# Weight loads ahead of the stage's other transfers, the head quotient taken in SBUF, and sigmoid written with tanh

## What was changed

It has three parts.

1. On SyncE's queue `load(c)` comes first, and the other transfers of job c-3's steps (instead of job c-2's) come after it. Some of the transfers move to other steps: the past rows' registers and log forget values from step 36 to 33, the first keys to 35 and 38, the first values from 44 to 42, later keys one step earlier, later values one step earlier; the mLSTM state from r = 21 to 20 with two semaphores for its halves, its stores one step earlier. The turning of x starts at step 119 instead of 116.
2. ScalarE copies a head's numerator from PSUM to SBUF. TensorE's next head waits for that copy and for VectorE's last read of bank 7; the quotient is multiplied in SBUF.
3. Each sigmoid is half of one plus tanh of half the argument: `Tanh` with scale 0.5 on ScalarE (biases halved once at the start), and (t + 1) times the other factor in one VectorE instruction in place of the plain product. The halves are folded into the gain columns, the split of `merged`, the FFN product and the last residual addition.

The addresses of the local tiles (`OFF`) are new throughout, `mixA` has one slot instead of two, a few semaphores are joined, and the clearing of `gbias` goes from VectorE to GpSimd.

```diff
-XT0 = 116
+XT0 = 119
...
             def past_rows_in():
-                sp.wait_ge(pages_in, 16)
+                sp.wait_ge(past_in, 32)
...
+            def first_keys():
                 sp.wait_ge(qblk_ready, AH + 1)
                 sp.wait_ge(scores_done, 4 * AH)
-                for b2 in range(2):
-                    page_rows("cache_k", kp[b2], kp_in[b2], b2)
+                page_rows("cache_k", kp[0], kp_in[0], 0)
...
-                if step == 36:
+                if step == 33:
                     past_rows_in()
-                if step == SAMPLE0 + 3:
+                if step == 35:
+                    first_keys()
+                if step == 38:
+                    page_rows("cache_k", kp[1], kp_in[1], 1)
+                if step == SAMPLE0 + 1:
                     sp.wait_ge(pv_done, 4 * AH)
                     for b2 in range(2):
                         page_rows("cache_v", vp[:, b2], vp_in[b2], b2)
...
-                    if q % 8 == 2:
+                    if q % 8 == 1:
...
-                    if q % 8 == 4:
+                    if q % 8 == 3:
...
-                if q % 8 == 0 and 8 <= q < 32:
-                    p = q // 8
+                if q % 8 == 7 and 0 <= q < 24:
+                    p = q // 8 + 1
...
-                if r == 21:
+                if r == 20:
...
-                if 25 <= r < 33:
-                    b = r - 25
+                if 24 <= r < 32:
+                    b = r - 24
...
-                if step == XT0 - 2:
+                if step == 112:
...
             for c in range(NJ):
-
-                for step in STEP_OF.get(c - 2, ()):
+                load(c)
+
+                for step in STEP_OF.get(c - 3, ()):
                     before(step)
-                load(c)
...
-                    biased(c, sig_o[:, i, :], BO + i, ACT.Sigmoid)
+                    biased(c, sig_o[:, i, :], BO + i, ACT.Tanh, 0.5)
...
+                h, rest = divmod(r - 10, 3)
+                if rest == 0 and 0 <= h < MH:
+                    act.wait_ge(mpv_done, 4 * (h + 1))
+                    act.activation(h_t[:, h, 0:TP], psum[:, 6, :], ACT.Copy).then_inc(num_out, 1)
...
                     if h and j == 0:
-                        pe.wait_ge(h_ready, h)
+                        pe.wait_ge(num_out, h)
+                        pe.wait_ge(den_out, h)
...
-                link(dve.tensor_tensor(e, psum[:, 7, :], e, ALU.max))
+                dve.tensor_tensor(e, psum[:, 7, :], e, ALU.max).then_inc(den_out, 1)
+                dve.wait_ge(den_out, h + 1)
                 link(dve.reciprocal(e, e))
-                dve.tensor_tensor(h_t[:, h, 0:TP], psum[:, 6, :], e, ALU.mult).then_inc(h_ready, 1)
+                dve.wait_ge(num_out, h + 1)
+                link(dve.tensor_tensor(h_t[:, h, 0:TP], h_t[:, h, 0:TP], e, ALU.mult))
...
-                    dve.tensor_tensor(halves(dst), acc(c % 2), halves(gate), ALU.mult).then_inc(psum_free[c % 2], 1)
+                    dve.scalar_tensor_tensor(halves(dst), halves(gate), 1.0, acc(c % 2), ALU.add, ALU.mult).then_inc(psum_free[c % 2], 1)
```

More of the change, by code:

```diff
@@ L148 @@
 OFF = {
[L149 to L163, removed]
@@ new lines @@
+    "a_last": 2304, "a_last_t": 2336, "decay": 6976, "h_t": 13120, "hs_s": 11584, "c_st": 22432, "c_t": 38816,
+    "k_own": 118976, "n0": 106688, "cp_st": 108736, "np_st": 0, "qn": 56480, "num": 57504, "den": 86976,
+    "sig_o": 127168, "ym_hi": 2368, "mg_hi": 59584, "xs2": 24384, "xT": 117952, "sq": 47424, "hn": 12224,
+    "f_rows": 106688, "f_cols": 2304, "f_last": 10624, "hid_hi": 24384, "hid_lo": 72864, "u_f": 52032, "y_f": 0,
+    "s_f": 3712, "p_rows": 16832, "p_hi": 6016, "p_lo": 95904, "f_out": 26624, "gate_p": 18432, "emb": 54432,
@@ L165 @@
+    "y_t": 0, "y_rows": 18432,
 }
@@ L573, in _ @@
         def _(pool):
-            pool.memset(ws[:], 0.0).then_inc(ws_zero, 1)
+            pool.memset(ws[:], 0.0).then_inc(zeroed, 1)
+            pool.memset(gbias[:], 0.0).then_inc(zeroed, 1)
             pool.memset(ones[:], 1.0).then_inc(consts_ready, 1)
@@ L729, in out_of @@
                         evicted(act, c - 3)
-                    biased(c, gateC[:, i % 2, :], BG + 2 * KD + i, ACT.Sigmoid)
+                    biased(c, gateC[:, i % 2, :], BG + 2 * KD + i, ACT.Tanh, 0.5)
                 elif kind == "ga":
@@ L733, in out_of @@
                         evicted(act, c - 3)
-                    biased(c, gateA[:, i % 2, :], BG + i, ACT.Sigmoid)
+                    biased(c, gateA[:, i % 2, :], BG + i, ACT.Tanh, 0.5)
                 elif kind == "gm":
@@ L737, in out_of @@
                         evicted(act, AT_JOB[("om", i - 3)])
-                    biased(c, gateM[:, i % 3, :], BG + KD + i, ACT.Sigmoid)
+                    biased(c, gateM[:, i % 3, :], BG + KD + i, ACT.Tanh, 0.5)
                 elif kind == "ua":
@@ L753, in out_of @@
                         act.wait_ge(xple_ready, i - 1)
-                    act.activation(halves(gate_p[:, i % 2, :]), acc(c % 2), ACT.Sigmoid).then_inc(psum_free[c % 2], 1)
+                    act.activation(halves(gate_p[:, i % 2, :]), acc(c % 2), ACT.Tanh, scale=0.5).then_inc(psum_free[c % 2], 1)
             def step(n):
@@ L936, in _ @@
                     act.wait_ge(fconv_done, i + 2)
-                    act.activation(s_f[:], y_f[:], ACT.Sigmoid).then_inc(fsig_done, 1)
+                    act.activation(s_f[:], y_f[:], ACT.Tanh, scale=0.5).then_inc(fsig_done, 1)
                 else:
@@ L1257, in memory @@
                         if r == 20:
-                            pe.wait_ge(h_ready, MH)
+                            pe.wait_ge(num_out, MH)
+                            pe.wait_ge(den_out, MH)
                         else:
@@ L1414, in link @@
                 dve.wait_ge(dve_step, links[0])
-            dve.memset(gbias[:], 0.0).then_inc(gzero, 1)
             dve.wait_ge(cols_done, 1)
-            dve.tensor_copy(cols1[:], psum[:, 4, 0:ROWS1]).then_inc(cols_ready, 1)
+            link(dve.tensor_copy(cols1[:], psum[:, 4, 0:ROWS1]))
+            dve.tensor_scalar(cols1[:, BO:BO + WT], cols1[:, BO:BO + WT], 0.5, None, ALU.mult)
+            dve.tensor_scalar(cols1[:, GMH:GMH + WT], cols1[:, GMH:GMH + WT], 0.5, None, ALU.mult)
+            dve.tensor_scalar(cols1[:, BG:BG + 3 * KD], cols1[:, BG:BG + 3 * KD], 0.5, None, ALU.mult).then_inc(cols_ready, 1)
             dve.wait_ge(cols_done, 2)
@@ L1611, in memory @@
                     link(dve.reciprocal(e_all[:, h, :], e_all[:, h, :]))
-                    link(dve.tensor_tensor(h_t[:, h, 0:TP], h_t[:, h, 0:TP], e_all[:, h, :], ALU.mult))
+                    link(dve.scalar_tensor_tensor(h_t[:, h, 0:TP], h_t[:, h, 0:TP], cols1[:, GMH + h:GMH + h + 1], e_all[:, h, :], ALU.mult, ALU.mult))
                     evicted(dve, JO + h)
-                    last = dve.scalar_tensor_tensor(h_t[:, h, 0:TP], h_t[:, h, 0:TP], cols1[:, GMH + h:GMH + h + 1], sig_o[:, h, 0:TP], ALU.mult, ALU.mult)
+                    last = dve.scalar_tensor_tensor(h_t[:, h, 0:TP], sig_o[:, h, 0:TP], 1.0, h_t[:, h, 0:TP], ALU.add, ALU.mult)
                     if h == MH - 1:
@@ L1634, in memory @@
                     link(dve.reciprocal(hs_s[:], hs_s[:]))
-                    link(dve.tensor_tensor(h_t[:, :, TP:T], h_t[:, :, TP:T], hs_s[:], ALU.mult))
                     for h in range(MH):
-                        last = dve.scalar_tensor_tensor(h_t[:, h, TP:T], h_t[:, h, TP:T], cols1[:, GMH + h:GMH + h + 1], sig_o[:, h, TP:T], ALU.mult, ALU.mult)
-                    last.then_inc(ym_full, 1)
+                        last = dve.scalar_tensor_tensor(h_t[:, h, TP:T], h_t[:, h, TP:T], cols1[:, GMH + h:GMH + h + 1], hs_s[:, h, :], ALU.mult, ALU.mult)
+                    link(last)
+                    dve.scalar_tensor_tensor(h_t[:, :, TP:T], sig_o[:, :, TP:T], 1.0, h_t[:, :, TP:T], ALU.add, ALU.mult).then_inc(ym_full, 1)
                     dve.wait_ge(ymhi_ready, 1)
@@ L1706, in out_of @@
                     if kind == "om":
-                        link(dve.tensor_copy(mg_hi[:, i, :], merged[:, i, :]))
-                        dve.tensor_tensor(mg_lo[:, i, :], merged[:, i, :], mg_hi[:, i, :].bitcast(F32), ALU.subtract).then_inc(mg_ready, 1)
+                        link(dve.tensor_scalar(mg_hi[:, i, :], merged[:, i, :], 0.5, None, ALU.mult))
+                        dve.scalar_tensor_tensor(mg_lo[:, i, :], merged[:, i, :], 0.5, mg_hi[:, i, :].bitcast(F32), ALU.mult, ALU.subtract).then_inc(mg_ready, 1)
                 elif kind == "wo":
```

78 lines of the change are left out of this document (42 added, 36 removed).

## The program it belongs to

```python
z = h @ w_in + b_in                       # 1024 x 8208: attention, mLSTM, conv and gate columns
ya = fox(aq, ak, av, log_sigmoid(af))     # 8 heads x 64; sample tokens also read 512 past rows by page table
hm = mlstm(mq, mk, mv, mi, log_sigmoid(mf), C, n, m)   # 4 heads x 128
#   h_t = num / max(|den|, exp(-m_t)) for each head
ym = sigmoid(mo) * rmsnorm(hm, g_mhead)
yc = (cb * dwconv3(cc * cx)) @ w_oc
merged = sigmoid(ga) * (ya @ w_oa) + sigmoid(gm) * (ym @ w_om) + sigmoid(gc) * yc
x += merged @ w_o
x += (silu(dwconv3(ua) + b) * ub) @ w_down        # ua, ub = rmsnorm(x) @ w_up
x += sigmoid(rmsnorm(x) @ w_ple_gate) * (p @ w_ple)
```

## Baseline

| | |
|---|---|
| median of 3 runs | 1675.43 us (1668.41 to 1676.34) |
| profiled execution, its own time | 1662.07 us |
| its span, first to last instruction | 1660.3 us |
| mean granted TensorE clock | 0.928 of full |

### One profiled run, no edit

The page is one execution under the profiler, slowest core; times in us unless marked ns, Lnnn a source line. Parts: engine busy times, 40 slices in busy tenths (PEclk is TensorE's granted clock), DMA queues, the critical chain, the costliest instruction groups (busy, mean ns, idle before and its releaser), DMA issues.

```text
span 1660.3 us, 21709 instructions
## 1 busy us (share of the span) xinstructions
PE 1433.7 (86%) x9211; PEld 1255.5 (76%) x9211; DVE 603.3 (36%) x779; ACT 446.6 (27%) x738; POOL 490.7 (30%) x278
## 2 busy tenths in 40 slices
PE   4799999991987777988786969879999999999795
PEld 3798777671665455668675969869999999999794
DVE  2300222210000100032551642667773377155765
ACT  2233332430212212224333313123222222122331
POOL 2332433330211111112112322335343333333540
PEclk9899999996999888979988979989999999999897
DMA  5267432133354252224224463322232223222221
GB/s 126 25 86 113 53 43 40 31 34 86 108 90 107 64 89 77 34 36 39 39 32 94 84 90 71 101 64 65 78 89 79 88 79 87 81 86 71 70 64 62
DMA packets 198079, 118.49 MB, mean 71 GB/s; under 512 B 13377, under 2 KB 186697, under 8 KB 197820
## 3 DMA queue, kind: packets, MB, share of 16 engines
q1 hardware_dynamic: 194326, 115.81, 34.2%
q10 hardware_dynamic: 3656, 1.29, 0.3%
HBM read 109.72 MB, written 7.35 MB: 71 GB/s over the span
## 4 chain that ended last, share of the span: by engine, by line
PE 69%; DMA 10%; DVE 6%; ACT 5%; SPq 4%; issue 3%; POOL 2%; ACTq 1%; DVEq 0%
PE psum L1032 18%; PE psum L1033 17%; PE psum L1037 17%; DMA raw<-in_w_in 9%; PE psum L1189 2%; PE psum L1144 2%; SPq L457 1%; PE psum L1090 1%; PE psum L1092 1%; PE psum L1110 1%; DVE hn L1439 1%; POOL a_lo L594 1%; PE psum L1135 1%; SPq L477 1%; SPq L481 1%
## 5 line engine op out<-in xcount | busy, mean ns | idle before, releaser
L587 POOL TENSOR_TENSOR w_lo<-raw,w_hi 128x1024 fp32r<-128x1024 f32 (+3 forms) x180 | 393.8, 2189 | 1005.7 <-ACT w_hi L708 1005.5
L1032 PE MATMUL psum<-a_hi,w_hi 128*128 128x288 f32 x1760 | 499.9, 309 | 9.3 <-ACT gateM L713 7.3
L1033 PE MATMUL psum<-a_lo,w_hi 128*128 128x288 f32 x1760 | 485.1, 300 | 0.0
L1032 PEld LDWEIGHTS psum<-a_hi,w_hi 128*128 128x128 f32 x1760 | 341.5, 194 | 34.6 <-issue 25.3
L708 ACT ACTIVATE w_hi<-raw 128x1024 fp32r<-128x1024 f32 (+3 forms) x180 | 173.3, 964 | 637.5 <-PE psum L1037 331.5
L1033 PEld LDWEIGHTS psum<-a_lo,w_hi 128*128 128x128 f32 x1760 | 341.4, 194 | 2.8 <-issue 2.8
L1037 PE MATMUL psum<-a_hi,w_lo 128*128 128x288 f32 x1760 | 269.7, 295 | 0.0
L1037 PEld LDWEIGHTS psum<-a_hi,w_lo 128*128 128x128 f32 x1760 | 246.4, 188 | 0.1
L1032 PE MATMUL psum<-hid_hi,w_hi 128*128 128x288 f32 x352 | 95.3, 296 | 1.5 <-ACT w_hi L708 1.5
L1033 PE MATMUL psum<-hid_lo,w_hi 128*128 128x288 f32 x352 | 95.3, 295 | 0.0
L1678 DVE SCALAR_TENSOR_TENSOR y_f<-u_f,cols,y_f 128x512 f32<-128x512 f32 x44 | 74.2, 1686 | 1.6
(11 more groups left out here) (385 smaller groups left out, 1999.9 us busy)
## 6 DMA issues: line engine op xcount, KB each, us to landing
raw<-in_w_in SPq DMA_DIRECT2D x64, 512.0 KB, 8.4
raw<-in_w_up SPq DMA_DIRECT2D x44, 512.0 KB, 3.8
kp<-in_cache_k SPq DMA_DIRECT2D x32, 256.0 KB, 3.5
vp<-in_cache_v SPq DMA_DIRECT2D x32, 256.0 KB, 4.3
raw<-in_w_down SPq DMA_DIRECT2D x16, 512.0 KB, 4.0
xs<-in_x_prompt SPq DMA_DIRECT2D x8, 512.0 KB, 9.6
raw<-in_w_o SPq DMA_DIRECT2D x8, 512.0 KB, 4.1
raw<-in_w_ple_gate SPq DMA_DIRECT2D x8, 512.0 KB, 4.1
```

The lines of the kernel that those rows point to most:

```text
L587: pool.tensor_tensor(w_lo[:, c % 3, 0:kt, :], raw[:, c % 3, 0:kt, :], w_hi[:, c % 2, 0:kt, :].bitcast(F32), ALU.subtract).then_inc(lo_read ...
L1032: pe.matmul(dst, w_hi[:, slot, k, :], xhi[:, at_tile[k], cols], start=(k == 0), stop=False)
L1033: pe.matmul(dst, w_hi[:, slot, k, :], xlo[:, at_tile[k], cols], start=False, stop=False)
```

## Measured

Faster: a run takes 6.0% less time than it did.

| | before | after |
|---|---|---|
| median of the runs | 1671.92 us (1662.10 to 1676.34) | 1569.25 us (1566.66 to 1577.28) |
| profiled execution, its own time | 1662.07 us | 1577.28 us |
| its span | 1660.3 us | 1575.5 us |
| mean granted clock | 0.928 | 0.944 |

The change makes the kernel faster: 0.9396 of the time before, 95% interval 0.9346 to 0.9447. The medians fell by 102.7 us where the sum had 80.6. The two profiled executions differ by 84.8 us, but they lie at opposite ends of their kernels' runs: 1662 is the fastest of before, 1577 the slowest of after.

The account below looks back on a forecast made before the run. TensorE bounds the kernel: 1433.7 of 1660.3 us busy, plus 227 idle, largely from late weights. Terms 43 + 8.5 + 5 - 1 + 13 + 8.5 + 3.9 - 0.3 = 80.6 us off the 1675.4 median give 1595 us, range 1568 to 1626.

Parts of the forecast that it names:

- rival (b): Whole kernel: the gaps' slow clock comes back too and nothing new waits; all upper bounds, 104 us, 1571 us; chance 0.09.
- Queue order, sample attention: Three cycles of sample attention: loads issued first remove seven gaps and slow clock; gain 43 us, bounds 25 and 46.
- Start of the sample stage: Gaps of 3.28 and 5.99 us there go with the new queue order; gain 8.5 us, bounds 3 and 11.
- The 34.44 us gap: TensorE's gap at load 34: about 29 us stay, load 34 goes out 4 us sooner; gain 5, bounds 3 and 10.
- Tokens out: 15 token stores move behind load 16, first exponential waits for key stores; loss 1 us, bounds gain 3, loss 8.
- The head's quotient: Three waits of TensorE's next head: reciprocal and product leave the path; gain 13 us, bounds 11 and 15.
- Around job 68: Load 70 goes ahead of state loads and stores; root costs 1.5, load 71 3; gain 8.5 us, bounds 4 and 13.
- Tables: Gate and exponential share a table, some 25 loads fewer, most hidden; gain 3.9 us, bounds 0 and 6.
- Tanh's arithmetic: VectorE's (t + 1) x replaces a product: nothing, bounds gain 1, loss 4; small instructions at the start lose 0.3 us.
- rival (a): Queue order: bursts behind the weights make most loads late; gain only 48 us, so 1627 us; chance 0.17.
- the doubt about the ring order: Sample attention: ring-order consumption would keep 7.9 us landings and gain 46; the load at 139.21 (13.16 us) spoke against it.
- rival (d): Slower: 18 loads with rows or states behind them land past 21 us; with 22 us each, 1702 us; chance 0.03.

Follow-up runs that it names:

- again: The changed kernel with no edit, timed and profiled a second time: 1572.0 us, ratio 0.9416 to the kernel before.
- order_back: The changed kernel with the queue order put back, SyncE issuing its steps ahead of the weights at the old step numbers: 1637.58 us, ratio 0.9798.
- head_back: The changed kernel with the head's quotient put back, VectorE dividing out of PSUM again: 1592.75 us, ratio 0.9532.
- tanh_back: The changed kernel with Sigmoid again, VectorE instructions of the same number and shape, and no halvings at the start: 1582.73 us, ratio 0.9471.
- pages_spread: The changed kernel with page-number reads and small page loads spread behind the weights of jobs 4 to 11, a token-store wait left out: 1541.15 us, ratio 0.9227.
- tokens_wait: The changed kernel with ScalarE's wait for the key stores moved to its first write over their tile (job 16): 1561.29 us, ratio 0.9324.
- other_columns: The changed kernel with the weights of ga4 and gm4 read from the columns of ga5 and gm5: 1564.29 us, ratio 0.9377.
- all_moved: The changed kernel with the key-store wait moved, page reads and small loads spread, and the halvings behind the first norm: 1532.16 us, ratio 0.9176.

## Looking back

### Why the prediction was right, and where not

The direction, the main mechanism and the range (1568 to 1626) held. The predicted time, 1595, is 26 us above the median: 22 by which the sum was too small, and 3.5 by which the median of before had been higher when the prediction was made. The measured time is nearer to rival (b), 1571, in which the slow clock behind the gaps comes back and nothing new waits. But (b) is not what happened, and that its figure fits is luck: the tokens out cost some 11 us where 8 was the most, and three gains went over their upper bounds: the cycles of the sample attention with 50.4 us over 46, the heads with 20.8 over 15, the tables with 10.7 over 6.

The table cuts the kernels at the starts of some `w_hi` conversions and gives by how much longer each stage takes than in `again`, from the timelines of single executions; the last column groups the prediction's terms in the same way.

| stage, jobs | before | order_back | head_back | tanh_back | after | predicted |
|---|---|---|---|---|---|---|
| start, to 12 | -2.9 | +0.2 | -0.1 | -1.9 | +0.3 | -0.3 |
| token rows, to 20 | -12.5 | -11.1 | +1.4 | +1.2 | +2.0 | -1 |
| prompt attention, to 36 | +9.5 | +4.6 | -0.8 | +5.2 | -0.7 | +7.6 |
| sample attention, to 52 | +60.9 | +65.6 | 0.0 | +0.5 | +1.9 | +51.5 |
| side rows of the memory, to 60 | +0.2 | -1.1 | -1.3 | +0.7 | +0.3 | +1.3 |
| heads and states, to 72 | +34.2 | +9.2 | +19.7 | +7.0 | +2.9 | +21.5 |
| the rest | +3.2 | +1.7 | +1.5 | +1.9 | +1.0 | 0 |
| sum, unrounded | +92.6 | +69.0 | +20.5 | +14.8 | +7.8 | +80.6 |

The column `after` is the same kernel as `again` in its other profiled execution, so it tells how far a row can be trusted. Its 2.9 us stand between jobs 70 and 72, where all other kernels have a stretch at 1.2 GHz and `again` alone has none. Windows of the same 83 matmuls in `after`, and then in `again`:

```profile
820.19:833.99 13.80, 13.80 (x83) 12.95 (x84) 6.96 (x6) 1.20 (x2) 2.99 (x3) 0.77 0.60 92
```

```profile
816.21:827.22 11.01, 11.01 (x83) 10.43 (x84) 6.41 (x6) 1.20 (x2) 3.38 (x3) 1.00 0.71 115
```

The gap ahead of them is 2.63 us in the one and 2.65 in the other. So every number in the row of jobs 60 to 72 is some 3 us higher than it would be against `after`, by chance in `again` and not by the part undone. Why the clock held in `again` is open.

- **Queue order, sample attention: right in kind, too small.** Loads first cure all gaps, as said. The bound of 46 was wrong: it took the last cycle's 54.3 us of TensorE work as the work at full clock, though its row has a clock of 0.95 and a gap of 7.89 us in it. At 1.00 the cycle is 52.39 us, and the three gave 50.4. The 1 us a cycle for late loads did not come.
- **Start of the sample stage: right.** 3.28 and 5.99 became 1.65 and 2.57 us, the latter behind the burst of rows that the prediction named.
- **The 34.44 us gap: right.** 30.30 stay, 4.1 of the 5 went; `pages_spread` shows that the register loads and small loads were the whole of it, for with them away nothing of it stays.
- **Tokens out: the step that failed.** "the 15 issues take about 10 us, the landing 4" were 12.7 us (163.70 to 176.43; the first store alone holds the queue 3.59) and 7.3 (176.43 to 183.70), and the late start, 2.9 us, came on top. The loss is 11, beyond the bound of 8. It is the price of the same rule that won the sample stage: in this stage the stores, not the weights, were what the path waited for. `tokens_wait` shows that only the wait's place was at fault; in the new layout another tile lies over the keys' rows.
- **The head's quotient: right in kind, mis-sized.** 13 was 20.8 (20.5 in the profiles, of which the three windows show 16.5 and jobs 70 to 72 the 3 us that are chance in `again`), beyond the bound of 15 either way. "The short slow-clock stretches after each gap, about 0.7" for all three are 1.86 us behind one. The gaps themselves, 3 by 3.68, are 11 of it.
- **Around job 68: right.** 13.05 us became 1.06 and 2.63, as 1.5 and 3 were said. The new order gives 9.2 us from job 60 to 72 against `again`, 6.2 against `after`, where 8.5 were said.
- **Tables: mis-sized.** 3.9, and 1.3 counted under the long gap, were 10.7. The places that the sum had came out much as said: 1.95 and 1.42 us of gap for 3.9, and 1.46 for 1.3. What it had at nothing is the slow clock behind such gaps and the load before ga4's gate (5.47 us against 3.72), behind a late load of weights; the gap at the states is 3.27 against 2.65. Of the 7.0 us from job 60 to 72 some 3 are chance in `again`. "Most lie beside TensorE's work" holds: 25 by 1.28 us is 32.
- **Tanh's arithmetic** costs nothing that shows; from job 104 to 172 `again`, `before` and the kernels with one part undone keep their distances to 0.5 us. The start's 0.3 us is 2.9. Some 1.6 of it is one more square on VectorE that takes long (three of 2.37, 2.59 and 2.90 us, where two of 2.74 and 2.90 stood; the others take 0.75); the rest is open.

One reading of the prediction was wrong, though the sum survives it. It took the load at 139.21 as slowed by the stores issued behind it. That load is cx0's (job 14). In `again` it goes out at 142.17, no store before 163.01, and it takes as long:

```profile
DMA to landing us min/median/max: 13.3/13.3/13.3
```

The load at 760.35 is ga4's, which lands in 8.3 us from another column (`other_columns`). The one of 18.3 us is cb0's, which took 13.4 in `again`, where the stores are issued right behind it and not ahead. So these rows were no sign that bursts behind the weights make them late, for which rival (a) and the doubt about the ring order used them. The last section tells which blocks come late. A small one: the 65 us that rival (d) gives to the queue order are 64 by the sum's own terms; nothing hangs on it.

The three parts undone one by one cost 65.6 + 20.8 + 10.7 = 97.1 us, the whole change 1670.95 - 1572.0 = 99.0: within a few us they do not need each other, and little is left for what no run undid by itself, the new addresses and the later turning of x. Over all kernels clock and gaps go together: from before to `all_moved` the idle time falls from 226.6 to 124.1 us and TensorE's busy time, for the same 9211 matmuls, from 1433.7 to 1408.0. So over these two kernels 1 us of gap was worth 1.25 us.

### What to carry to other kernels

Price a gap of TensorE with the clock behind it: read the granted clock of the windows around it, and take the work at 1.00 from a stage without gaps, never from one that still has a gap. When weights are put ahead of everything in a queue, look for the one transfer that something waits for and that the old order sent early; a store's wait can be moved to where its tile is really written again. Many small issues (register reads, 4 KB loads) held a weight load back where they stood in one block; in `pages_spread`, four behind each load cost nothing that shows. Before a slow landing is put down to what is issued beside it, look whether the same block of the matrix is as slow in another order. And compare stages with two executions of one kernel before a difference of 3 us is called an effect.

### What was not expected of the hardware

The loads of `w_in` are alike in size and shape (128 partitions, 8 rows each, 512 B a piece, rows 32832 B apart), and their landing depends on the column. In `before`, `again`, `order_back` and `all_moved` the blocks at bytes 22592, 26688 and 30784 of the row (ga4, gm4, gc4), and those at 2048, 6176, 10272 and 18496 (a4, m0, m8, cx0) took 12.5 to 17.1 us, and the one at 14400 (cb0) 13.4 to 18.3. These eight are all the blocks that begin 2 KB, or up to 64 B more, behind a multiple of 4 KB. Most others took 5.3 to 10 us. Others were as late where much was in the queue: a0 to a2 at the start, and m9, whose load goes out 1.2 us behind m8's in `before` and `order_back` (17.3 and 17.0 us; 10.4 and 11.9 in the other two). `other_columns` shows for two of the eight that it is the place; for the rest that is argued from their landings alone. Loads of `w_up`, as large, land faster; fourteen of them in `after`, between 1060 and 1150 us:

```profile
DMA to landing us min/median/max: 3.6/3.8/4.2
```

The Trainium skill's "DMA: Bandwidth & Descriptors", section "Latency and other measured facts", says of copies with row pitches at large powers of two that a pad of 4 KB restored the rate and one of 192 B did not; the mechanism is an inference there. The pitch here is 64 B over 32 KB, which is no such pitch exactly, and the loads of this matrix take longest; no run here changes the pitch, and the difference between column blocks is not told there. Why these columns is open.
